# Unrolled expert loop with the gather right behind the scatter, 8 KB weight runs, and permuted rows and SwiGLU values

## Chip, cores and metric

The kernel runs on one core of a Trainium2 chip. The metric is the device time of one execution in microseconds (us), as the median of several timed runs; smaller is better. A profile is one execution recorded by the hardware. Its times come from the span between its first and its last instruction.

## What is computed

A two-layer backbone over 512 latent tokens and 256 context tokens of width 1024, in fp32. Layer 0 mixes tokens by a Mamba-2 scan and neighbourhood attention, layer 1 by grouped-query attention. After each mixer comes a mixture of 32 experts, which is what the change touches:

```python
xn2 = rmsnorm(h, norm2_g) * (1 + m4) + m3            # (T, 1024), T = 768 in layer 0, 512 in layer 1
s = sigmoid(xn2 @ router_w)                           # (T, 32); one group of 4, then the top 2 in it
for each expert e, over the tokens routed to it:
    hid = silu(x @ w_gate[e]) * (x @ w_up[e])         # w_gate, w_up: (1024, 512)
    y   = hid @ w_down[e]                             # w_down: (512, 1024)
f = weights[:, 0] * y_first + weights[:, 1] * y_second
h = h + m5 * f
```

The weights of one expert are 3 x 2 MB, so 32 experts are 201 MB a layer. They are read once each.

## The kernel before

**Stages.** The program is a row of stages, each a block with one instruction stream per engine and its own semaphores. `moe` calls them for a layer: `norm_stage` (rows normalised, modulated, written to the DRAM tensor `rows`, transposed into `xT` for the router), `router_stage` (choice of experts, a table `slots` with one list of token numbers and pair numbers per expert, of which the first 128 entries per expert are read back into `idxs`), `experts_stage` (one block of up to 128 rows per expert, all 32 experts), `more_blocks_stage` (only if an expert has over 128 rows; its engines read a flag and skip it otherwise) and `combine_stage`.

**One expert.** GpSimd (POOL) gathers its rows from `rows` into `xb` (L1499, an indirect DMA of 128 indices, of which those past the expert's count are out of bounds and move nothing). TensorE transposes them in eight 128x128 pieces (L1594, `turn_rows`). ScalarE copies the transposed rows to fp32r as a high part (L1648), VectorE subtracts for the low part (L1693). Every fp32 product is made as three fp32r products of high and low parts (`split_products`, L1466). So the weights are split as well: each 1 MB piece (half a matrix) is loaded by SyncE (L1452, `load_piece`), copied by ScalarE (L1643, `high`) and subtracted by VectorE (L1688, `low`). Gate and up take 24 products of 512 columns each, into PSUM banks 0 and 1. ScalarE makes SiLU (L1658), VectorE multiplies (L1707), TensorE transposes the hidden values in four pieces (L1620), they are split (L1674, L1711), and the down product takes 24 products into banks 2 and 3. ScalarE copies y (L1653), POOL scatters it to the DRAM tensor `pairs` (L1505).

**Buffers and waits.** There is one raw buffer, one high and one low buffer for each of `wg`, `wu`, `wd`, in two halves p with a semaphore each. A load of expert e+1 waits until the low part of expert e is made (`lo_ok`); a high part waits until the product that used the old one is done (`used`). There is one `xb`, one `yo`, one `hid`, and two sets of transposed rows.

**Order.** The order on each engine is written out by hand in `experts_stage`. `expert_loop` runs experts 0 and 1, then a hardware loop over pairs, then the last two. In each turn TensorE does up(e) (24 products), the first half of gate(e+1) (12), the transposes of hidden(e), the second half of gate(e+1) (12), `turn_rows(e+2)` and down(e) (24). SyncE loads, in turn, up(e+1), gate(e+2), down(e+1). ScalarE does the high parts of down(e), up(e+1) and gate(e+2) around hidden and rows, and copies y(e) last. The position of an expert's index list depends on the loop register, and POOL first copies the list into a fixed buffer, from which the indirect DMA takes it:

```python
for i, s, e in expert_loop(pool):
    if not is_last(e, 1):
        fetch(e + 2)                  # wait gather(e+1) landed, copy idxs (L1564), wait x_turned, gather
    wait_alone(k, pool, y_out, 16 * e)
    stage_index(1, ..., e)            # copy idxs (L1564)
    wait_alone(k, pool, y_ok, e + 1)
    scatter_rows(k, pool, T, r["yo"], r["idx"][1]).then_inc(y_out, 16)
```

**Layout of the contraction.** Row index `k * 128 + p` of the gate and up matrices lies on partition p (`"a (k p) n -> p (a k) n"`), so a partition reads one row, 2 KB, from each 128th row; for down it reads 4 KB.

Of the kernel before, what the change touches and what calls it, by code (L numbers as in the profile page):

```python
# [16 lines left out]
F32 = mybir.dt.float32  # L17
# [3 lines left out]
ALU = mybir.AluOpType  # L21
# [3 lines left out]
P = 128  # L25
# [208 lines left out]
def norm_stage(k, src, tiles, g_row, mod, xT, scratch, rows_out=None, out=None, prefetch=None,  # L234
               split=None):
# [27 lines left out]
    with k.stage() as block:  # L263
# [34 lines left out]
        def _(dve):  # L298
# [19 lines left out]
            for i, t in enumerate(tiles):  # L318
                cond = (0 if t < LT else 1) if mod else 0
                if i >= 2:  # L320
                    if turning:
                        dve.wait_ge(turned, i - 1)
                    if dst is not None:
                        dve.wait_ge(stored[i % 2], 16 * (i // 2))
                last = dve.scalar_tensor_tensor(out=xn[:, i % 2, :], in0=src(t), scalar=stat[:, 2, i:i + 1],  # L325
                                                in1=gains[:, cond, :], op0=ALU.mult, op1=ALU.mult)
                if mod:
                    link(last)
                    last = dve.tensor_tensor(xn[:, i % 2, :], xn[:, i % 2, :], shifts[:, cond, :], ALU.add)  # L329
# [925 lines left out]
def router_stage(k, T, r):  # L1255
# [191 lines left out]
def load_piece(k, layer, r, eng, n, p, e):  # L1447
# [5 lines left out]
                  w.rearrange("a (k p) n -> p (a k) n", p=P)[:, p * half:(p + 1) * half, :]).then_inc(r["w_in"][n][p], 16)  # L1453
# [16 lines left out]
def expert_loop(eng):  # L1470

    for e in (0, 1):
        yield 0, e, e
    with eng.Fori(1, NE // 2 - 1) as i:
        yield i, 0, 2 * i
        yield i, 1, 2 * i + 1
    for e in (NE - 2, NE - 1):
        yield NE // 2 - 1, e % 2, e


def wait_from(eng, sem, n):

    if not isinstance(n, int) or n > 0:
        eng.wait_ge(sem, n)


def wait_alone(k, eng, sem, n):

    wait_from(eng, sem, n)
    if not isinstance(n, int):
        eng.sem_inc(k.passed, 1)
# [13 lines left out]
def experts_stage(k, layer, T, r):  # L1509
# [3 lines left out]

# [11 lines left out]
    h_turned, hhi_ok, hT_ok, y_ok, idx_ok = (k.sem("hidden_T"), k.sem("hidden_T_high"), k.sem("hidden_T_low"),  # L1525
                                             k.sem("y_copied"), k.sem("idx_staged"))

    def is_last(e, ahead=0):
        return isinstance(e, int) and e + ahead >= NE - 1
# [8 lines left out]
    with k.stage() as block:  # L1538
        k.stage_sems += [s for n in KINDS for s in r["w_in"][n]]

        @block.sync
        def _(sp):
            def load(n, p, e):

                sp.wait_ge(lo_ok[n], 2 * e - 1 + p)
                load_piece(k, layer, r, sp, n, p, e)

            for p in range(2):
                load("wg", p, 1)
            for i, s, e in expert_loop(sp):  # L1550
                if not is_last(e):
                    for p in range(2):
                        load("wu", p, e + 1)
                    if not is_last(e, 1):
                        for p in range(2):
                            load("wg", p, e + 2)
                    for p in range(2):
                        load("wd", p, e + 1)

        @block.gpsimd  # L1560
        def _(pool):
            def stage_index(slot, count, e):
                at = r["idxs"][:, e, :] if isinstance(e, int) else r["idxs"][:, bass.ds(e, 1), :].rearrange("p a w -> p (a w)")
                pool.tensor_copy(r["idx"][slot], at).then_inc(idx_ok, 1)  # L1564
                wait_alone(k, pool, idx_ok, count)

            def fetch(e):

                wait_alone(k, pool, x_in, 16 * e)
                stage_index(0, e + 1 if isinstance(e, int) and e < 2 else 2 * e - 1, e)  # L1570
                wait_alone(k, pool, x_turned, e)
                gather_rows(k, pool, r["xb"], r["idx"][0]).then_inc(x_in, 16)


            pool.memset(r["xb"], 0.0).then_inc(cleared, 1)
            pool.wait_ge(cleared, 1)
            fetch(0)
            fetch(1)
            for i, s, e in expert_loop(pool):
                if not is_last(e, 1):  # L1580
                    fetch(e + 2)
# [568 lines left out]
```

## Time and profile before

| | |
|---|---|
| median of the timed runs | 3785.52 us (3 runs, 3775.52 to 3785.56) |
| profiled execution, span | 3802.1 us |
| PE busy, share of the span | 3031.2 us, 80% |
| DVE busy | 2034.8 us, 54% |
| ACT busy | 1569.4 us, 41% |
| POOL busy | 468.7 us, 12% |
| mean granted TensorE clock | 0.847 |
| DMA | 563.75 MB, mean 148 GB/s |

For the profiled execution no time but its span, from the first to the last instruction, is known; it lies 0.44% above the median of the timed runs. Busy time of PE is that of pipelined matmuls, so it says how long the engine had work, not how near it was to its peak. PE is the matmuls, PEld the weight loads beside them, DVE is VectorE, ACT ScalarE, POOL GpSimd, SP SyncE. A row with "[x <-R]" says that the engine sat idle for x us before it, ended by R.

### The profile page before, as it was taken

To read this page: it belongs to the slowest core of one execution; us is meant where nothing else is said; L and a number is where in the kernel's file an instruction comes from. 1 tells how busy PE (TensorE), PEld (TensorE's weight loads), DVE (VectorE), ACT (ScalarE), POOL (GpSimd) and SP (SyncE) were. 2 spreads that over 40 slices of the span, in tenths; PEclk is the share of its full clock that TensorE was granted. 3 is DMA by queue.
4 is the path that set the end of the run, shared out by engine and by line. 5 is a ranking of instruction groups with operands and counts; after the bars stand their busy time and mean duration, and the time that the engine had idled before them with its cause. 6 is when DMAs were issued, how large, how long until landed. Compare 5 with 4: busy or idle time off the path is not lost. (4 is left out here: it accounts for less than half of the span.)

```text
span 3802.1 us, 34498 instructions
## 1 busy us (share of the span) xinstructions
PE 3031.2 (80%) x12334; PEld 2194.5 (58%) x12334; DVE 2034.8 (54%) x2228; ACT 1569.4 (41%) x1825; POOL 468.7 (12%) x312
## 2 busy tenths in 40 slices
PE   7789997699888888648888888285998288888983
PEld 2277674488644445536676666273445267776763
DVE  6733536232245453246676767436553277777774
ACT  5522331211133332136666666222442166666663
POOL 0000001100000000012332232000000123332320
PEclk9888658799977778668999999695999589999996
DMA  8810001122110101338888887310001378888883
GB/s 310 312 46 6 1 1 44 44 67 62 42 20 16 19 15 45 131 120 297 281 308 299 292 300 275 142 45 12 1 1 40 130 274 311 295 300 307 309 296 116
DMA packets 295656, 563.75 MB, mean 148 GB/s; under 512 B 64867, under 2 KB 79563, under 8 KB 295499
## 3 DMA queue, kind: packets, MB, share of 16 engines
q1 hardware_dynamic: 276479, 541.31, 40.6%
q0 software_dynamic: 19072, 21.05, 1.6%
q8 instruction: 65, 1.06, 0.1%
q14 instruction: 40, 0.33, 0.0%
HBM read 566.99 MB, written 41.44 MB: 160 GB/s over the span
## 5 line engine op out<-in xcount | busy, mean ns | idle before, releaser
L1688 DVE TENSOR_TENSOR expert_parts<-expert_raw,expert_parts 128x2048 fp32r<-128x2048 f32 x384 | 868.1, 2289 | 236.4 <-ACT expert_parts L1643 236.4
L1466 PE MATMUL ps<-expert_parts,expert_rows_T 128*128 128x512 f32 x3072 | 751.4, 400 | 4.7 <-DVE expert_rows_T L1693 4.7
L1643 ACT ACTIVATE expert_parts<-expert_raw 128x2048 fp32r<-128x2048 f32 x384 | 712.4, 1906 | 84.6 <-PEq L132 84.6
L1466 PEld LDWEIGHTS ps<-expert_parts,expert_rows_T 128*128 128x128 f32 x3072 | 577.8, 190 | 141.4 <-DVE expert_rows_T L1693 5.5
L1466 PE MATMUL ps<-expert_parts,expert_hidden_T 128*128 128x512 f32 x1536 | 421.3, 436 | 2.9 <-issue 2.9
L1466 PEld LDWEIGHTS ps<-expert_parts,expert_hidden_T 128*128 128x128 f32 x1536 | 324.6, 215 | 75.4 <-issue 3.3
L1594 PE MATMUL ps<-const,expert_rows 128*128 128x128 f32 x512 | 85.3, 320 | 232.8 <-DMA expert_rows<-rows,misc 232.8
L1564 POOL COPY misc<-misc 128x2 int32 (+1 forms) x128 | 216.2, 1689 | 60.0 <-DMA pairs<-expert_rows,misc 45.0
L1128 PE MATMUL ps<-xt,work 128*128 128x512 f32 x384 | 219.7, 733 | 1.8 <-ACT xt L1170 1.8
L1594 PEld LDWEIGHTS ps<-const,expert_rows 128*128 128x128 f32 x512 | 67.1, 162 | 258.9 <-DMA expert_rows<-rows,misc 258.3
L347 PE MATMUL ps<-const,work 128*128 128x128 f32 x224 | 52.0, 410 | 184.5 <-DVE work L329 158.1
L1693 DVE TENSOR_TENSOR expert_rows_T<-ps,expert_rows_T 128x1024 fp32r<-128x1024 f32 x64 | 78.4, 1225 | 222.6 <-ACT expert_rows_T L1648 222.6
L1116 PE MATMUL ps<-const,misc 128*128 128x128 f32 x832 | 144.4, 315 | 60.3 <-ACT xt L1170 59.8
L1116 PEld LDWEIGHTS ps<-const,misc 128*128 128x128 f32 x832 | 111.8, 163 | 123.2 <-issue 103.7
L1505 POOL DMA_INDIRECT pairs<-expert_rows,misc x64 | 64.9, 1014 | 909.9 <-ACT expert_rows L1653 909.9
L1106 PE MATMUL ps<-work 64*128 64x512 f32 x256 | 166.0, 732 | 12.5 <-ACT misc L1151 10.1
L1648 ACT ACTIVATE expert_rows_T<-ps 128x1024 fp32r<-128x1024 f32 x64 | 65.6, 1026 | 242.5 <-PE ps L1594 242.5
L1315 POOL MEMSET work<- 128x384 int32 x2 | 0.8, 418 | 1289.1 <-issue 1289.1
L1128 PEld LDWEIGHTS ps<-xt,work 128*128 128x128 f32 x384 | 88.5, 239 | 122.4 <-issue 115.1
L347 PEld LDWEIGHTS ps<-const,work 128*128 128x128 f32 x224 | 42.0, 215 | 194.7 <-DVE work L329 166.5
L1196 DVE TENSOR_REDUCE misc<-ps 128x1 f32<-128x768 f32 (+1 forms) x96 | 74.6, 777 | 144.2 <-PE ps L1107 143.8
L1466 PE MATMUL ps<-mod_parts,cond_parts 128*2 128x512 f32 x576 | 137.6, 403 | 17.4 <-DVE mod_parts L482 17.4
(296 smaller groups left out, 4637.4 us busy)
## 6 DMA issues: line engine op xcount, KB each, us to landing
expert_raw<-in_moe_w_gate_dram SPq DMA_DIRECT2D x128, 1024.0 KB, 5.7
expert_raw<-in_moe_w_up_dram SPq DMA_DIRECT2D x128, 1024.0 KB, 7.2
expert_raw<-in_moe_w_down_dram SPq DMA_DIRECT2D x128, 1024.0 KB, 7.1
mod_raw<-in_w_mod_dram SPq DMA_DIRECT2D x48, 1024.0 KB, 5.9
naqkv_raw<-in_ab_w_in_dram SPq DMA_DIRECT2D x24, 512.0 KB, 3.5
work<-pairs SPq DMA_DIRECT2D x20, 512.0 KB, 8.8
work<-mods SPq DMA_DIRECT2D x16, 512.0 KB, 6.9
work<-rpb_flat SPq DMA_DIRECT2D x32, 224.0 KB, 6.2
```

The lines of the kernel that those rows point to most:

```text
L347: tr = pe.transpose(k.ps[:, 2 * (i % 2) + kk // 4, (kk % 4) * P:(kk % 4 + 1) * P], xn[:, i % 2, kk * P:(kk + 1) * P], k.ident)
L1106: pe.matmul(k.ps[:, 2 * (n % 2), :], qT(h, u), kT(h, 0, N_LAT), start=True, stop=True)
L1116: tr = pe.transpose(k.ps[:, 4 + kt // 4, (kt % 4) * P:(kt % 4 + 1) * P], prob_of(n)[:, kt * P:(kt + 1) * P], k.ident)
L1128: mm = pe.matmul(k.ps[:, 6 + i % 2, 0:src.shape[1]], vv(h, kt + (LT if is_ctx else 0)), src, start=(kt == 0), stop=(kt == keys - 1))
L1196: dve.tensor_reduce(s[:, 1:2], scores_ps(n), AX.X, ALU.max, negate=True).then_inc(mx_done, 1)
L1466: mm = pe.matmul(out, stat[a], move[b], start=(first and i == 0), stop=(last and i == 2))
L1564: pool.tensor_copy(r["idx"][slot], at).then_inc(idx_ok, 1)
L1594: tr = pe.transpose(k.ps[:, 4 + kk // 4, (kk % 4) * P:(kk % 4 + 1) * P], r["xb"][:, kk * P:(kk + 1) * P], k.ident)
L1643: act.activation(piece(r[n + "_hi"], p), piece(r[n], p), ACT.Copy).then_inc(hi_ok[n], 1)
L1648: act.activation(r["xT"][s][0], x_ps, ACT.Copy).then_inc(xhi_ok, 1)
L1688: dve.tensor_tensor(piece(r[n + "_lo"], p), piece(r[n], p), piece(r[n + "_hi"], p).bitcast(F32), ALU.subtract).then_inc(lo_ok[n], 1)
L1693: dve.tensor_tensor(r["xT"][s][1], x_ps, r["xT"][s][0].bitcast(F32), ALU.subtract).then_inc(xT_ok, 1)
```

## The change

Four things are changed together.

1. `experts_stage` is unrolled over all 32 experts, and the copies of index lists are gone: POOL passes `idxs[:, e, :]` straight to the indirect DMAs. It issues gather(e), then scatter(e-2), with the waits on `x_turned` and `y_ok` alone.
2. The order is another one. TensorE: gate(e+1), transposes of hidden(e), up(e+1), `turn_rows(e+2)`, down(e). ScalarE: y(e-1), high of down(e), first half of gate(e+2), hidden, SiLU(e+1), the other half and up(e+2) around the rows. VectorE to match. SyncE loads gate(e+2), down(e+1), up(e+2).
3. The contraction index is laid out as `p * 8 + k` (gate, up, router) and `p * 4 + k` (down), so that each partition reads one run of 8 KB per piece.
4. To match, the rows written by `norm_stage` are permuted (`interleaved=True`), and so are the hidden values: SiLU writes with a stride, and the product reads the up values with a stride. The transposes then find contiguous 128-column pieces.

```diff
@@ norm_stage
+                if interleaved:
+                    last = dve.scalar_tensor_tensor(out=xn[:, i % 2, :].rearrange("p (k q) -> p q k", k=KD),
+                                                    in0=src(t).rearrange("p (q k) -> p q k", k=KD),
+                                                    scalar=stat[:, 2, i:i + 1],
+                                                    in1=gains[:, cond, :].rearrange("p (q k) -> p q k", k=KD),
+                                                    op0=ALU.mult, op1=ALU.mult)
...
+                    if interleaved:
+                        x3 = xn[:, i % 2, :].rearrange("p (k q) -> p k q", k=KD)
+                        last = dve.tensor_tensor(x3, x3, shifts[:, cond, :].rearrange("p (q k) -> p k q", k=KD), ALU.add)
@@ router_stage
-            sp.dma_start(rw, io["router_w"].rearrange("(k p) e -> p k e", p=P)).then_inc(rw_in, 16)
+            sp.dma_start(rw, io["router_w"].rearrange("(p k) e -> p k e", p=P)).then_inc(rw_in, 16)
@@ load_piece
-                  w.rearrange("a (k p) n -> p (a k) n", p=P)[:, p * half:(p + 1) * half, :]).then_inc(r["w_in"][n][p], 16)
+                  w.rearrange("a (p k) n -> p (a k) n", p=P)[:, p * half:(p + 1) * half, :]).then_inc(r["w_in"][n][p], 16)
@@ experts_stage, SyncE
+            load("wg", 1)
+            load("wu", 1)
+            for e in range(NE):
+                if e + 2 < NE:
+                    load("wg", e + 2)
+                if e + 1 < NE:
+                    load("wd", e + 1)
+                if e + 2 < NE:
+                    load("wu", e + 2)
@@ experts_stage, POOL
-            fetch(0)
-            fetch(1)
-            for i, s, e in expert_loop(pool):
...
+            for e in range(NE + 2):
+                if e < NE:
+                    if e >= 1:
+                        pool.wait_ge(x_turned, e)
+                    gather_rows(k, pool, r["xb"], r["idxs"][:, e, :]).then_inc(x_in, 16)
+                if e >= 2:
+                    pool.wait_ge(y_ok, e - 1)
+                    scatter_rows(k, pool, T, r["yo"], r["idxs"][:, e - 2, :]).then_inc(y_out, 16)
             pool.wait_ge(y_out, 16 * NE)
@@ experts_stage, TensorE
+            gate_up("wu", 0)
+            for e in range(NE):
+                if e + 1 < NE:
                     pe.wait_ge(silu_ok, e + 1)
                     pe.wait_ge(xT_ok, e + 2)
-                    gate_up("wg", 0, 1 - s, e + 1)
+                    gate_up("wg", e + 1)
                 pe.wait_ge(hid_ok, e + 1)
                 for kk in range(DE // P):
                     tr = pe.transpose(k.ps[:, 6, kk * P:(kk + 1) * P], r["hid"][:, kk * P:(kk + 1) * P], k.ident)
                 tr.then_inc(h_turned, 1)
-                if not is_last(e):
-                    gate_up("wg", 1, 1 - s, e + 1)
-                if not is_last(e, 1):
+                if e + 1 < NE:
+                    gate_up("wu", e + 1)
+                if e + 2 < NE:
                     turn_rows(e + 2)
@@ experts_stage, ScalarE
+                act.activation(r["hid"].rearrange("p (k q) -> p q k", k=DE // P),
+                               k.ps[:, 0, :].rearrange("p (q k) -> p q k", k=DE // P), ACT.Silu).then_inc(silu_ok, 1)
...
+            for e in range(NE):
+                if e >= 1:
+                    copy_y(e - 1)
                 for p in range(2):
                     high("wd", p, e)
+                if e + 2 < NE:
+                    high("wg", 0, e + 2)
                 act.wait_ge(h_turned, e + 1)
                 act.activation(r["hT"][0], h_ps, ACT.Copy).then_inc(hhi_ok, 1)
+                if e + 1 < NE:
                     silu(e + 1)
+                if e + 2 < NE:
+                    high("wg", 1, e + 2)
+                    high("wu", 0, e + 2)
+                    high_rows_T(e + 2)
+                    high("wu", 1, e + 2)
+            copy_y(NE - 1)
@@ experts_stage, VectorE
+            def hidden(e):
+                dve.wait_ge(silu_ok, e + 1)
+                dve.wait_ge(used["wu"], 2 * e + 2)
+                hid = r["hid"].rearrange("p (k q) -> p k q", k=DE // P)
+                dve.tensor_tensor(hid, hid, k.ps[:, 1, :].rearrange("p (q k) -> p k q", k=DE // P), ALU.mult)\
+                    .then_inc(hid_ok, 1)
...
                 for p in range(2):
                     low("wd", p, e)
+                if e + 2 < NE:
+                    low("wg", 0, e + 2)
                 dve.wait_ge(hhi_ok, e + 1)
                 dve.tensor_tensor(r["hT"][1], h_ps, r["hT"][0].bitcast(F32), ALU.subtract).then_inc(hT_ok, 1)
+                if e + 2 < NE:
+                    low("wg", 1, e + 2)
+                    low("wu", 0, e + 2)
+                if e + 1 < NE:
+                    hidden(e + 1)
+                if e + 2 < NE:
+                    low_rows_T(e + 2)
+                    low("wu", 1, e + 2)
@@ moe
-               k.rw[:, 0:8 * D], rows_out=k.rows, prefetch=first_expert)
+               k.rw[:, 0:8 * D], rows_out=k.rows, prefetch=first_expert, interleaved=True)
```

## Rows read from the trace of the kernel before

**Rows 1.** First line of the profile's page
```profile
span 3802.1 us, 34498 instructions
```
**Rows 2.** One line's instructions (L1505), over the expert stage of layer 0
```profile
L1505 POOL DMA_INDIRECT pairs<-expert_rows,misc x32: 969/1013/1019, 1711.4 to 2403.5; - x32
```
**Rows 3.** Timeline of one turn, layer 1: start us, us, what, idle before
```profile
3581.90 8.57 PE L1466 MATMUL ps<-expert_parts,expert_rows_T 128*128 128x512 f32 x36
...
3584.00 1.02 POOL L1505 DMA_INDIRECT pairs<-expert_rows,misc  x1 [13.88 <-ACT expert_rows L1653]
...
3585.02 2.27 POOL L1564 COPY misc<-misc 128x2 int32 x1
...
3588.24 2.13 POOL L1499 DMA_INDIRECT expert_rows<-rows,misc  x1 [0.95 <-POOL misc L1564]
...
3590.66 3.04 PE L1466 MATMUL ps<-expert_parts,expert_rows_T 128*128 128x512 f32 x12
...
3595.22 1.09 PE L1594 MATMUL ps<-const,expert_rows 128*128 128x128 f32 x8 [1.51 <-DMA expert_rows<-rows,misc]
...
3596.07 5.72 PE L1466 MATMUL ps<-expert_parts,expert_hidden_T 128*128 128x512 f32 x24
...
3601.63 8.56 PE L1466 MATMUL ps<-expert_parts,expert_rows_T 128*128 128x512 f32 x36
```
**Rows 4.** Timeline of the turn before that one
```profile
3573.88 1.09 PE L1594 MATMUL ps<-const,expert_rows 128*128 128x128 f32 x8 [2.44 <-DMA expert_rows<-rows,misc]
...
3574.73 7.33 PE L1466 MATMUL ps<-expert_parts,expert_hidden_T 128*128 128x512 f32 x24
```
**Rows 5.** Busy time by stretch, with PEclk, for the two down products
```profile
3573.90:3582.00 8.10, 8.10 (x33) 6.67 (x34) 5.36 (x3) 4.63 (x3) 0.00 (x0) 0.79 0.62 233
3595.20:3601.80 6.60, 6.58 (x33) 5.61 (x34) 4.28 (x4) 4.63 (x3) 0.00 (x0) 1.00 0.69 265
```
**Rows 6.** Chain of waits on PE, layer 0, then layer 1
```profile
PE ps L1594 <- DMA expert_rows<-rows,misc: 86.1, 27, 4.2
...
PE ps L1594 <- DMA expert_rows<-rows,misc: 70.5, 27, 3.4
```
**Rows 7.** Busy time by stretch: PE, PEld, DVE, ACT, POOL, PEclk, DMA, GB/s
```profile
1711.40:2403.50 692.10, 593.33 (x2556) 475.29 (x2554) 477.29 (x271) 421.81 (x301) 199.37 (x121) 0.94 0.80 283
3085.30:3750.60 665.30, 584.21 (x2556) 468.63 (x2554) 477.25 (x271) 421.84 (x301) 199.49 (x120) 0.95 0.80 289
```
**Rows 8.** Waits of 20 to 240 us: weight loads on PE, modulation stage
```profile
PEld ps L1466 <- issue: 75.0, 482, 0.3
```
**Rows 9.** Two of the costliest groups of the page: busy, mean ns | idle before
```profile
L1688 DVE TENSOR_TENSOR expert_parts<-expert_raw,expert_parts 128x2048 fp32r<-128x2048 f32 x384 | 868.1, 2289 | 236.4 <-ACT expert_parts L1643 236.4
...
L1643 ACT ACTIVATE expert_parts<-expert_raw 128x2048 fp32r<-128x2048 f32 x384 | 712.4, 1906 | 84.6 <-PEq L132 84.6
```
**Rows 10.** The gather's line (L1499), all 64: issue to landing
```profile
DMA to landing us min/median/max: 3.3/8.3/9.5
```
**Rows 11.** Two weight loads of one turn (L1452), each with its landing
```profile
L1452 SPq DMA_DIRECT2D expert_raw<-in_moe_w_gate_dram x1: 373/373/373, 3601.7 to 3601.7; - x1
...
DMA to landing us min/median/max: 5.1/5.1/5.1
...
L1452 SPq DMA_DIRECT2D expert_raw<-in_moe_w_up_dram x1: 373/373/373, 3615.6 to 3615.6; - x1
...
DMA to landing us min/median/max: 6.8/6.8/6.8
```
**Rows 12.** DMA rate in 40 slices of 20 to 200 us (modulation stage)
```profile
GB/s 12 88 371 274 350 370 379 375 370 372 370 389 366 377 374 364 394 372 371 344 389 387 361 374 380 365 386 367 375 409 408 102 22 98 320 383 250 0 0 0
```
**Rows 13.** Timeline of the router: a strided and a contiguous read on DVE
```profile
1617.05 0.49 DVE L1379 TENSOR_REDUCE work<-work 128x24 f32<-128x192 f32 x1
...
1636.59 0.35 DVE L1401 TENSOR_REDUCE work<-work 128x6 f32<-128x192 f32 x1
```
**Rows 14.** Groups of instructions on DVE in the norm stage, layer 0
```profile
L325 DVE SCALAR_TENSOR_TENSOR work<-stream,misc,work 128x1024 f32<-128x1024 f32 x6 | 7.7, 1281 | 9.3 <-DMA rows<-work 9.2
```

More of the change, by code:

```diff
@@ L234, in norm_stage @@
 def norm_stage(k, src, tiles, g_row, mod, xT, scratch, rows_out=None, out=None, prefetch=None,
-               split=None):
+               split=None, interleaved=False):
     nc = k.nc
@@ L1467, in split_products @@
     return mm
[L1470 to L1484, printed above, removed]
 def wait_alone(k, eng, sem, n):
-    wait_from(eng, sem, n)
+    eng.wait_ge(sem, n)
     if not isinstance(n, int):
@@ L1524, in experts_stage @@
                                                 k.sem("gate_silu"), k.sem("hidden"))
[L1525 to L1529, printed above, removed]
+    h_turned, hhi_ok, hT_ok, y_ok = k.sem("hidden_T"), k.sem("hidden_T_high"), k.sem("hidden_T_low"), k.sem("y_copied")
     def piece(ap, p):
@@ L1542, in _, with load @@
         def _(sp):
[L1543 to L1550, printed above, removed]
-                if not is_last(e):
-                    for p in range(2):
-                        load("wu", p, e + 1)
-                    if not is_last(e, 1):
[L1555 to L1558, printed above, removed]
+            def load(n, e):
+                for p in range(2):
+                    sp.wait_ge(lo_ok[n], 2 * e - 1 + p)
+                    load_piece(k, layer, r, sp, n, p, e)
@@ L1567, in fetch @@
[L1567 to L1572, printed above, removed]
             pool.memset(r["xb"], 0.0).then_inc(cleared, 1)
             pool.wait_ge(cleared, 1)
-            fetch(0)
-            fetch(1)
-            for i, s, e in expert_loop(pool):
-                if not is_last(e, 1):
-                    fetch(e + 2)
-                wait_alone(k, pool, y_out, 16 * e)
-                stage_index(1, NE + e + 1 if is_last(e, 1) else 2 * e + 4, e)
-                wait_alone(k, pool, y_ok, e + 1)
-                scatter_rows(k, pool, T, r["yo"], r["idx"][1]).then_inc(y_out, 16)
+            for e in range(NE + 2):
[6 more added lines that the diff above has]
+                    scatter_rows(k, pool, T, r["yo"], r["idxs"][:, e - 2, :]).then_inc(y_out, 16)
@@ L1695, in _ @@
             low("wg", 0, 0)
-            low_rows_T(0, 0)
+            low_rows_T(0)
             for n, p, e in (("wg", 1, 0), ("wu", 0, 0), ("wu", 1, 0)):
                 low(n, p, e)
-            low_rows_T(1, 1)
-            for p in range(2):
-                low("wg", p, 1)
-            for i, s, e in expert_loop(dve):
+            low_rows_T(1)
+            for n in ("wg", "wu"):
+                for p in range(2):
+                    low(n, p, 1)
+                    if n == "wg" and p == 1:
+                        hidden(0)
@@ L1703, in _ @@
+            for e in range(NE):
                 for p in range(2):
                     low("wd", p, e)
-                dve.wait_ge(silu_ok, e + 1)
-                dve.wait_ge(used["wu"], 2 * e + 2)
-                dve.tensor_tensor(r["hid"], r["hid"], k.ps[:, 1, :], ALU.mult).then_inc(hid_ok, 1)
-                if not is_last(e):
-                    low("wu", 0, e + 1)
+                if e + 2 < NE:
+                    low("wg", 0, e + 2)
                 dve.wait_ge(hhi_ok, e + 1)
                 dve.tensor_tensor(r["hT"][1], h_ps, r["hT"][0].bitcast(F32), ALU.subtract).then_inc(hT_ok, 1)
-                if not is_last(e):
-                    low("wu", 1, e + 1)
@@ L1714, in _ @@
-                if not is_last(e, 1):
-                    low_rows_T(s, e + 2)
-                    for p in range(2):
-                        low("wg", p, e + 2)
+                if e + 2 < NE:
[6 more added lines that the diff above has]
+                    low("wu", 1, e + 2)
 def more_blocks_stage(k, layer, T, r):
```

81 lines of the change are left out of this document (34 added, 47 removed).

## The prediction, on record before the changed kernel ran

> **What bounds the kernel now.** I read the page first: the span is 3802.1 us [rows 1], and its forty slices show two long stretches in which TensorE, VectorE, ScalarE and DMA are all busy, the two expert stages. From the first to the last of its 32 scatters the stage of layer 0 lasts 692.1 us [rows 2], that of layer 1, counted in the same way, 665.3 us [rows 7]; together they are 36% of the span, with 31 turns each. The reader is to see there that the mean turn takes 22.3 us in layer 0 and 21.5 us in layer 1.
>
> The timeline of one turn then says what a turn is made of [rows 3]. TensorE goes through 36 products, four transposes, 12 products, eight transposes of the gathered rows and the 24 down products. From 3581.90 to 3601.63 that is 19.73 us, of which 1.51 us is a wait, and the row names the gather as what ended it. So TensorE alone needs 19.73 - 1.51 = 18.22 us a turn. The wait is usually longer: 86.1 us over 27 turns, 3.19 us each, in layer 0, and 70.5 us over 27, 2.61 us each, in layer 1 [rows 6]. No other wait of TensorE is of that size. It also has a second price. After a wait of 2.44 us the 24 down products took 7.33 us against 5.72 us after the short one [rows 3, 4], and the granted clock of that stretch was 0.79 against 1.00 [rows 5], so part of it ran at the lower of the two levels. A long wait thus costs about 1.6 us more than itself.
>
> The last two turns of a stage have no rows to turn, so they need 18.22 - 1.09 = 17.13 us [rows 3]. The other 29 turns average (692.1 - 34.3) / 29 = 22.68 us in layer 0 and (665.3 - 34.3) / 29 = 21.76 us in layer 1 [rows 2, 7]. The distance to 18.22 us is 4.46 and 3.54 us, of which the waits are 3.19 and 2.61 and the clock is most of the rest.
>
> The other engines have room. VectorE is busy 477.29 / 31 = 15.4 us a turn, ScalarE 421.81 / 31 = 13.6 us [rows 7]. DMA is the near one: in one turn the first weight load lands at 3601.7 + 5.1 = 3606.8 and the sixth at 3615.6 + 6.8 = 3622.4 [rows 11], five loads of 1 MB in 15.6 us, 3.12 us each with the gather and scatter among them. Six are 18.7 us.
>
> **The POOL queue.** Its order is scatter, copy of the next index, gather. The scatter ends at 3585.02, the copy takes 2.27 us, a pause of 0.95 follows, and the gather starts at 3588.24 [rows 3], 3.22 us after the scatter. TensorE starts on its rows 6.98 us after that. The change deletes the copies and the waits about them. The gather still follows the scatter of three experts before, so it can't move ahead of that, but it starts up to 3.2 us sooner; I take 3.0, leaving a short pause. In this turn TensorE was ready at 3595.22 - 1.51 = 3593.71 and would find the rows at 3592.2 instead of 3595.2. The mean wait falls from 3.19 to about 0.2 us in layer 0 and from 2.61 to nothing in layer 1, and with it the loss of clock. Bounds: all of the wait stays (below), none stays (18.22 us a turn).
>
> **The new order on TensorE, ScalarE, VectorE.** Nothing is added to TensorE: the same 72 products and 12 transposes. The up product of expert e+1 now stands ahead of the down product of e. Counted from the end of a down product, the gate products take to 5.7 us, the hidden transposes to 6.3, the up products to 12.0. Today the same stretch is 36 plus 12 products, so the rows are due at the same place. In front of that, ScalarE now copies y first (it does so today too, without delay, since it is idle there), then makes six weight pieces of 1.91 us [rows 9]. Its last chain begins when the eight transposes are done, at 12.0 + 0.9 = 12.9 us: the copy of the new rows (half a piece, 1.0 us) and the last up piece end at 15.8 us, 2.4 us before the turn's end at 18.2. VectorE has 2.29 us a piece [rows 9]; the low part of the new rows (half a piece, 1.2 us) waits for the hidden product and ends near 16.8 us, 1.4 us before TensorE asks for it. I cost the order at nothing; its cover is this slack, and if it is gone the price is up to 1 us a turn.
>
> **Strided values.** The SiLU write, the hidden product and the two norm operations are now strided. The nearest rows are a reduce of 192 elements that reads with a stride, 0.49 us, against a contiguous one, 0.35 us [rows 13]: 0.73 ns an element more. For 512 elements that is 0.37 us on ScalarE and on VectorE, inside their slack (nothing, at most 0.4 us a turn). In the norm stages there are 12 such operations of 1024 elements in layer 0, the first of each pair now 1.28 us [rows 14], and 8 in layer 1. At 0.75 us more each that is 15 us at most and nothing at least. Part lies behind the wait for the stored rows, 9.3 us in layer 0 [rows 14]. I take half, +7 us. The router weights come in longer runs, at nothing.
>
> **8 KB runs.** Gate and up rows are read in runs of 2 KB today, down rows in 4 KB. The modulation stage, also 2 KB runs and nothing else, holds about 375 GB/s [rows 12], 2.8 us a load; the 3.12 us contain the row traffic. No row here shows 8 KB runs. Below, they change nothing (3.12 us); above, I let them remove the row traffic's share and a tenth more (2.5 us, 15 us a turn). I take no gain, as the nearest row is the same transfer. Then six loads are 18.7 us, and DMA and TensorE bound the turn together. The Trainium skill, DMA: Bandwidth & Descriptors, section Bandwidth, has 425 GB/s for a 16 MB transfer; by that a load would be an estimated 2.5 us, TensorE would bound alone, and no stretch here sustains it.
>
> **Unrolling.** It removes the loops and their register arithmetic, which hide behind other work, and adds straight-line code to fetch. In the modulation stage, straight-line under a saturated DMA, TensorE's longest wait for issue is 0.3 us [rows 8]. I cost it at nothing; 0.3 us a turn at most.
>
> **The sum.** A turn is the larger of 18.7 (DMA) and 18.4 (TensorE with the rest of its wait), plus 0.3 us since the two rarely fit exactly: 19.0 us. Layer 0 saves 29 x (22.68 - 19.0) = 107 us, layer 1 29 x (21.76 - 19.0) = 80 us. With +7 for the norms the kernel gains 180 us: the profiled execution goes from 3802.1 to 3622 us. The median of the timed runs, 3785.52, is 0.44% lower than that span, so it goes to about 3605 us.
>
> **Rivals.** (a) The loads get cheaper and the gather is never late: 18.3 us a turn, saving 29 x (4.38 + 3.46) = 227, less 7, so 3565 us. For it: the DMA rate that 2 KB runs reach leaves room; against: nothing here shows more. 25%.
> (b) The gather stays partly late, because the loads now leave DMA fewer pauses: a gather takes 3.3 us to land at best and 8.3 us at the median [rows 10], so traffic adds up to 5.0 us. At 20.5 us a turn the saving is 29 x (2.18 + 1.26) = 100, less 7: 3690 us. 20%.
> (c) The other side, slower: the gather's descriptors take turns with the loads', and each of these is now 8 KB. Traffic adds about 3.9 us to the landing (5.0 less some 1.1 us by which the gather of that turn, 2.13 us, is longer than the scatter's 1.02 [rows 3]). If longer runs double that for the gather, and for the scatter that now stands directly before it in its queue, it lands up to 2 x 3.9 - 3.0 = 4.8 us later than today; DMA is then less full, so I price it at 2.0 us a turn: 58 x 2.0 + 7 = +123, 3908 us. It decides once the added delay passes the 3.0 us gained. For it: landings differ by 5 us with traffic. Against: at 3590.37 the gather is issued, and lands after about what the loads already under way need, whatever their runs. 8%. The Trainium skill, DMA: Bandwidth & Descriptors, section Queues, rings and completion order, says an engine alternates between queues packet by packet; by that longer packets would lengthen the gather's turn, which is this rival. The spread of landings fits that and does not prove it.
> (d) The change does not do what it says: strided 8 KB reads are slower, 3.6 us a load, 21.6 us a turn. It gives 29 x (1.08 + 0.16) - 7 = 29 us, about 3757 us, or no gain at 3.8 us. 5%.
> The forecast, 18.7 to 19.6 us a turn, has 42%.
>
> **Range and chances.** From 3555 us (18.2 us a turn, no cost in the norms) to 3725 us (21 us a turn and 12 us in the norms) leaves out (c), most of (d) and the worst of (b). A change of 0.3%, 11 us, is what a measurement of this kernel can tell. Faster 0.88, within it 0.03, slower 0.09.
>
> **What would show it.** Right: POOL has scatter and gather back to back and no copy; TensorE's wait for expert_rows is under 0.5 us; the down products take 5.7 us; the granted clock of the stages is near 1.00; scatters are 19.0 us apart. A landing time above 8.3 us shows (b) or (c); six loads well under 18 us of DMA show (a). Wrong by another cause: TensorE waits for expert_parts or negb, which would mean that the order on ScalarE or VectorE has no slack; or norm operations of 2 us and more.

## The result, and the profile after

The changed kernel takes 3804.28 us, the median of 14 runs (3794.89 to 3812.28), against 3786.44 us for the kernel before in 14 runs beside them (3775.52 to 3803.55). The ratio is 1.0042 [1.0027, 1.0057], so it is slower by 0.4%, where the forecast was 180 us faster and its range ended at 3725. The profiled execution agrees: its span went from 3802.1 [rows 1] to 3805.8 us.

First the lines of the page after: the span, then three groups with count, busy time, mean ns, and the idle time before them with what ended it.

```profile
span 3805.8 us, 31892 instructions
...
L1664 DVE TENSOR_TENSOR expert_parts<-expert_raw,expert_parts 128x2048 fp32r<-128x2048 f32 x384 | 864.8, 2286 | 434.7 <-ACT expert_parts L1613 432.2
...
L1613 ACT ACTIVATE expert_parts<-expert_raw 128x2048 fp32r<-128x2048 f32 x384 | 727.1, 1916 | 465.4 <-DMA expert_raw<-in_moe_w_up_dram 327.7
...
L1493 POOL DMA_INDIRECT expert_rows<-rows,misc x64 | 120.3, 1879 | 55.4 <-PE ps L1564 35.9
```

The weight pieces take as long as before, 1916 and 2286 ns against 1906 and 2289 [rows 9]. What is new is the idle time ahead of them. ScalarE's went from 84.6 to 465.4 us, of which 327.7 us end with the load of an up matrix. The lines are L1613 for L1643 (high part), L1664 for L1688 (low part), L1493 for L1499 (gather), L1499 for L1505 (scatter).

The scatters of layer 0 and the windows of both stages, which answer to [rows 2] and [rows 7]:

```profile
L1499 POOL DMA_INDIRECT pairs<-expert_rows,misc x32: 976/2727/2733, 1722.3 to 2395.7; - x32
```
```profile
1722.30:2395.70 673.40, 580.73 (x2540) 464.93 (x2539) 469.73 (x269) 427.82 (x299) 137.79 (x61) 0.95 0.74 289
3086.00:3755.00 669.00, 581.18 (x2540) 465.18 (x2539) 470.02 (x269) 428.07 (x299) 133.44 (x60) 0.95 0.73 285
```

By the sum of the prediction, a turn now takes (673.4 - 34.3) / 29 = 22.04 us in layer 0 and (669.0 - 34.3) / 29 = 21.89 in layer 1, where 19.0 was forecast and 22.68 and 21.76 stood before. The two stages together became 15.0 us shorter, and the rest of the kernel 18.7 us longer. In that rest the norms took 8.5 us more (below) and the stretches from the router's first product to the first scatter 12.5 us more (127.4 us for 120.1 in layer 0, 108.0 for 102.9 in layer 1), for which the forecast had no term; all else was 2.3 us shorter.

Now the waits of 1760 to 2400 us (engine, line, what it waited for; us in total, times, longest), and one row of the same view for layer 1:

```profile
DVE expert_parts L1664 <- ACT expert_parts L1613: 180.7, 57, 7.6
ACT expert_parts L1613 <- DMA expert_raw<-in_moe_w_up_dram: 151.4, 28, 6.5
PEld ps L1477 <- issue: 99.7, 29, 7.9
PE ps L1477 <- issue: 80.9, 28, 4.0
...
POOL expert_rows L1493 <- issue: 8.3, 27, 0.3
```
```profile
PE ps L1564 <- DMA expert_rows<-rows,misc: 0.4, 1, 0.4
```

The wait that the change was to remove is gone: TensorE waited 86.1 and 70.5 us for gathered rows [rows 6]; now that wait is absent in layer 0 and is 0.4 us, once, in layer 1. In its place TensorE waits 80.9 us over 28 turns, 2.9 us each, ahead of its gate products. The view calls it "issue", which names no cause. The timeline does.

One turn of layer 0 (start us, us, what, idle before):

```profile
2005.97 0.68 DVE L1675 TENSOR_TENSOR negb<-negb,ps 128x512 f32<-128x512 f32 x1
...
2007.70 9.10 DVE L1664 TENSOR_TENSOR expert_parts<-expert_raw,expert_parts 128x2048 fp32r<-128x2048 f32 x4
...
2007.88 7.38 PE L1477 MATMUL ps<-expert_parts,expert_rows_T 128*128 128x512 f32 x24 [3.98 <-issue]
2008.14 2.73 POOL L1499 DMA_INDIRECT pairs<-expert_rows,misc  x1 [17.30 <-ACT expert_rows L1624]
2011.18 1.90 POOL L1493 DMA_INDIRECT expert_rows<-rows,misc  x1 [0.31 <-issue]
2012.21 2.53 SPq L1463 DMA_DIRECT2D expert_raw<-in_moe_w_down_dram  x2
...
2014.78 0.91 SPq L1463 DMA_DIRECT2D expert_raw<-in_moe_w_up_dram  x2
...
2017.12 1.94 ACT L1613 ACTIVATE expert_parts<-expert_raw 128x2048 fp32r<-128x2048 f32 x1
...
2021.94 5.74 PE L1477 MATMUL ps<-expert_parts,expert_hidden_T 128*128 128x512 f32 x24
2024.19 1.92 ACT L1613 ACTIVATE expert_parts<-expert_raw 128x2048 fp32r<-128x2048 f32 x1 [5.13 <-DMA expert_raw<-in_moe_w_up_dram]
2026.01 1.00 ACT L1618 ACTIVATE expert_rows_T<-ps 128x1024 fp32r<-128x1024 f32 x1
2026.14 2.29 DVE L1664 TENSOR_TENSOR expert_parts<-expert_raw,expert_parts 128x2048 fp32r<-128x2048 f32 x1 [4.75 <-ACT expert_parts L1613]
...
2028.95 1.22 DVE L1669 TENSOR_TENSOR expert_rows_T<-ps,expert_rows_T 128x1024 fp32r<-128x1024 f32 x1
...
2030.27 2.11 PE L1477 MATMUL ps<-expert_parts,expert_rows_T 128*128 128x512 f32 x8 [2.59 <-issue]
```

Read it from the end. TensorE starts the gate products at 2030.27, 0.10 us after VectorE ended the low part of the new rows (2028.95 + 1.22 = 2030.17). That operation stood in VectorE's queue behind the low part of an up piece (2026.14), whose high part ScalarE made at 2024.19 after waiting 5.13 us for the load. ScalarE's copy of the new rows (2026.01) stood behind that piece too, although its rows had been turned by 2022.2.

Why is the load late? SyncE issued it at 2014.78. The first half of its buffer had been free since 2006.05, when the low part of the up piece of the expert before ended (2003.76 + 2.29; hidden follows it at 2005.97). But SyncE's queue is in order and the new order puts the load of down(e+1) first. This waits until VectorE has made the low part of down(e), the second of the four pieces that begin at 2007.70; its end is the issue at 2012.21. So this free half stayed unused for 8.7 us. Meanwhile DMA had little to do from 2007 to 2013 us (the row shows 2005 to 2032 us in 40 slices of 0.675 us):

```profile
GB/s 413 449 352 121 49 36 0 0 0 98 134 12 194 267 364 437 376 286 316 352 340 364 413 449 401 425 401 461 437 401 437 401 461 437 413 413 267 85 12 0
```

Then down, up and gate loads were under way together. The two up loads (the row of the issues, then the line of landings) landed 9.4 and 11.4 us after their issue, where it was 6.8 [rows 11]:

```profile
L1463 SPq DMA_DIRECT2D expert_raw<-in_moe_w_up_dram x2: 430/430/431, 2014.8 to 2015.3; - x2
...
DMA to landing us min/median/max: 9.4/10.4/11.4
```

So the first up piece landed at 2024.2, and the chain went on to TensorE. The lower clock came with the new wait: the 24 gate products after it took 7.38 us at a granted clock of 0.77, the up products later in that turn 5.86 at 1.00.

### The profile page after: what moved, and what is told of

It is laid out like the page before. It is cut to its first block and busy times, and to the rows that moved or that the text cites. A ratio compares the mean times of both kernels' runs of the same rounds, so it can differ in the third digit from the quotient of the medians.

```text
span 3805.8 us, 31892 instructions
## 1 busy us (share of the span) xinstructions
PE 3020.0 (79%) x12326; PEld 2185.7 (57%) x12334; DVE 2039.3 (54%) x2228; ACT 1590.0 (42%) x1825; POOL 338.5 (9%) x184
## 5 line engine op out<-in xcount | busy, mean ns | idle before, releaser
L1664 DVE TENSOR_TENSOR expert_parts<-expert_raw,expert_parts 128x2048 fp32r<-128x2048 f32 x384 | 864.8, 2286 | 434.7 <-ACT expert_parts L1613 432.2
L1477 PE MATMUL ps<-expert_parts,expert_rows_T 128*128 128x512 f32 x3072 | 805.9, 421 | 180.0 <-issue 173.3
L1613 ACT ACTIVATE expert_parts<-expert_raw 128x2048 fp32r<-128x2048 f32 x384 | 727.1, 1916 | 465.4 <-DMA expert_raw<-in_moe_w_up_dram 327.7
L1477 PEld LDWEIGHTS ps<-expert_parts,expert_rows_T 128*128 128x128 f32 x3072 | 609.7, 202 | 348.7 <-issue 196.9
L1477 PE MATMUL ps<-expert_parts,expert_hidden_T 128*128 128x512 f32 x1536 | 372.0, 398 | 19.7 <-DVE expert_hidden_T L1694 19.7
L1477 PEld LDWEIGHTS ps<-expert_parts,expert_hidden_T 128*128 128x128 f32 x1536 | 288.2, 191 | 79.5 <-issue 15.7
L1499 POOL DMA_INDIRECT pairs<-expert_rows,misc x64 | 162.0, 2532 | 1119.0 <-ACT expert_rows L1624 1119.0
L1181 ACT ACTIVATE xt<-ps 128x768 f32<-128x768 f32 x128 | 103.0, 805 | 83.4 <-PE ps L1127 82.5
L1477 PE MATMUL ps<-x_high,naqkv_parts 128*128 128x256 f32 (+1 forms) x512 | 125.6, 337 | 4.1 <-DVE naqkv_parts L493 4.1
L1200 DVE TENSOR_REDUCE misc<-ps 128x1 f32<-128x256 f32 x64 | 27.0, 422 | 188.0 <-PE ps L1118 187.8
L1493 POOL DMA_INDIRECT expert_rows<-rows,misc x64 | 120.3, 1879 | 55.4 <-PE ps L1564 35.9
L493 DVE TENSOR_TENSOR mod_parts<-mod_raw,mod_parts 128x2048 fp32r<-128x2048 f32 x48 | 109.9, 2292 | 27.3 <-DMA results<-in_b_mod_dram 14.6
## 6 DMA issues: line engine op xcount, KB each, us to landing
expert_raw<-in_moe_w_gate_dram SPq DMA_DIRECT2D x128, 1024.0 KB, 11.4
```

The costliest lines, as they stand in the source:

```text
L493: dve.tensor_tensor(slot(low_ring, c), slot(raw_ring, c), slot(high_ring, c).bitcast(F32), ALU.subtract).then_inc(lo_ok, 1)
L1181: act.activation(dst, src, ACT.Copy).then_inc(pt_ok, 1)
L1477: mm = pe.matmul(out, stat[a], move[b], start=(first and i == 0), stop=(last and i == 2))
L1493: return pool.indirect_dma_start(out=dst, out_offset=None, in_=k.rows, in_offset=bass.IndirectOffsetOnAxis(ap=idx[:, 0:1], axis=0), bounds ...
L1499: return pool.indirect_dma_start(out=k.pairs, out_offset=bass.IndirectOffsetOnAxis(ap=idx[:, 1:2], axis=0), in_=src, in_offset=None, bound ...
L1613: act.activation(piece(r[n + "_hi"], p), piece(r[n], p), ACT.Copy).then_inc(hi_ok[n], 1)
```

## Experiments

Two explanations stood against each other: the order of SyncE's queue holds the up loads back; or longer runs or unrolling cost what the gather gained. Layer 0's stage is given as its first to last scatter. Differences in us are those of medians. The kernel before, run beside each group of experiments, had medians of 3786 to 3803 us, so a difference between groups is uncertain by some 10 us; the ratios, each to the kernel before beside it, are free of that.

**1. The load of up ahead of that of down** in the changed kernel.

```diff
@@ experts_stage, SyncE
-                if e + 1 < NE:
-                    load("wd", e + 1)
                 if e + 2 < NE:
                     load("wu", e + 2)
+                if e + 1 < NE:
+                    load("wd", e + 1)
```


> The changed kernel with one edit: SyncE issues the loads of up(e+2) ahead of those of down(e+1). Theory (queue): in the changed kernel the up loads stand in SyncE's queue behind the down loads, which wait for the low part of down(e); so up(e+2) lands 16 us into a turn of 22.3 us, ScalarE waits 5 to 6.5 us for it, and the copy of the new rows stands behind that wait. Then this edit removes that wait, TensorE's wait before the gate products falls under 1 us and a turn goes from 22.3 to about 18.7 us: 58 x 3.5 = 200 us less, 3805.8 to about 3605 us. Rival (fetch): the idle time before the gate products, shown as issue, is fetch of the unrolled code; then the time stays at 3805 within 15 us. Rival (gather): the row traffic takes the place, a turn stays above 21 us.

Measured: 3637.66 us, ratio 0.9584 [0.9542, 0.9627]. Layer 0's stage fell from 673.4 to 603.2 us, (603.2 - 34.3) / 29 = 19.6 us a turn. Two exchanged loads gave back 167 us, 4.6% by the ratios. ScalarE no longer waits for up loads. The expected time, 3605 us, was missed by 33 us, since a wait for the gather returns, 2.1 us a time (waits of 1800 to 2300 us):

```profile
ACT expert_rows_T L1618 <- PE ps L1564: 59.3, 25, 5.8
PEld ps L1564 <- DMA expert_rows<-rows,misc: 34.2, 16, 4.0
PE ps L1564 <- DMA expert_rows<-rows,misc: 27.7, 13, 3.6
```

**2. The rows ahead of the late load**, SyncE's order as changed. If the up load stays late, the new rows need not stand behind it.

```diff
@@ experts_stage, ScalarE
-                    high("wu", 0, e + 2)
                     high_rows_T(e + 2)
+                    high("wu", 0, e + 2)
@@ experts_stage, VectorE
-                    low("wu", 0, e + 2)
                 ...
                     low_rows_T(e + 2)
+                    low("wu", 0, e + 2)
```


> The changed kernel with another edit: ScalarE copies the new rows ahead of the first high part of up(e+2), VectorE makes their low part ahead of the low part of up(e+2); the loads stay in their order. Theory (queue): the up load may land late, since its product is not due before 6 us into the next turn; TensorE's wait goes, a turn takes 18.5 to 19.5 us, about 3610 to 3660 us in all. Rival (load chain): the load of up is itself the bound, through the low part of down and the loads behind it; then a turn stays above 21 us and the time above 3740 us. Rival (fetch): no change, 3805 us.

Measured: 3735.88 us, ratio 0.9841 [0.9794, 0.9889]; stage 639.2 us. This lies in none of the expected ranges, between 3660 and 3740. It recovers 68 of the 167 us, so a part of the loss came by way of the rows that stood behind the late load. The rest didn't: with the rows first, the order of the two loads is still worth 65 us (experiment 10). ScalarE still waits for up loads, and TensorE now waits for the gather:

```profile
ACT expert_parts L1613 <- DMA expert_raw<-in_moe_w_up_dram: 83.3, 45, 3.9
...
PE ps L1564 <- DMA expert_rows<-rows,misc: 47.7, 21, 3.4
```

**3. Only the early gather**: the kernel before, unrolled, with the POOL order of the change; order and layout of before.

```diff
@@ experts_stage, POOL (kernel before)
-                if not is_last(e, 1):
-                    fetch(e + 2)
-                wait_alone(k, pool, y_out, 16 * e)
-                stage_index(1, ..., e)
...
+                    gather_rows(k, pool, r["xb"], r["idxs"][:, e, :]).then_inc(x_in, 16)
+                if e >= 2:
+                    pool.wait_ge(y_ok, e - 1)
+                    scatter_rows(k, pool, T, r["yo"], r["idxs"][:, e - 2, :]).then_inc(y_out, 16)
```


> The kernel before, unrolled and with POOL's part of the changed kernel (no index copies, gather right behind the scatter); order on the other engines, the 2 to 4 KB runs and the layout as before. This is the forecast's mechanism alone. Theory (the forecast's): the gather lands 3 us sooner, TensorE's wait falls from 3.2 and 2.6 us to under 0.5 us, turns of 18.7 to 19.3 us with DMA near its bound, 3605 to 3640 us. Rival (another wait takes its place at once): with DMA at 3.1 us a load, the loads or the split of the weights hold TensorE, turns above 20.5 us, 3700 us and more.

Measured: 3610.31 us, ratio 0.9516 [0.9473, 0.9558]; stages 586.1 and 579.7 us, so turns of 19.03 and 18.81 us. The forecast mechanism alone gives the forecast time, within 5 us. The wait for the gather shrinks but stays: 19.8 us over 23 turns after 1760 us, about 0.7 us a turn, where 0.2 was forecast. A turn of it (TensorE), and its windows, where PEclk is 0.99:

```profile
2001.46 8.56 PE L1466 MATMUL ps<-expert_parts,expert_rows_T 128*128 128x512 f32 x36
2009.86 0.60 PE L1601 MATMUL ps<-const,negb 128*128 128x128 f32 x4
2010.21 3.06 PE L1466 MATMUL ps<-expert_parts,expert_rows_T 128*128 128x512 f32 x12
2014.23 1.09 PE L1575 MATMUL ps<-const,expert_rows 128*128 128x128 f32 x8 [0.96 <-DMA expert_rows<-rows,misc]
2015.08 5.73 PE L1466 MATMUL ps<-expert_parts,expert_hidden_T 128*128 128x512 f32 x24
2020.64 1.56 PE L1466 MATMUL ps<-expert_parts,expert_rows_T 128*128 128x512 f32 x6
```
```profile
1701.10:2287.20 586.10, 558.38 (x2557) 448.47 (x2555) 477.17 (x272) 421.99 (x301) 115.49 (x60) 0.99 0.92 335
2967.40:3547.10 579.70, 557.93 (x2557) 448.30 (x2555) 477.22 (x272) 421.98 (x301) 115.22 (x61) 0.99 0.93 332
```

From 2001.46 to 2020.64 it is 19.18 us, with 0.96 us of wait and every product at its fast time.

**4. Only the unrolling.**

```diff
@@ expert_loop (kernel before)
-    for e in (0, 1):
-        yield 0, e, e
-    with eng.Fori(1, NE // 2 - 1) as i:
...
+    for e in range(NE):
+        yield e // 2, e % 2, e
```


> The kernel before with the expert loop unrolled and nothing else: the index copies, their waits and the order stay. Theory: the loop costs nothing, 3786 us within 15 us. Rival (part of the gain of the early gather came from the unrolling): below 3740 us. Rival (fetch of straight-line code costs): above 3810 us.

Measured: 3786.49 us, ratio 0.9965 [0.9941, 0.999]. At most a small gain; unrolling is not what was lost.

**5. Only the 8 KB runs**, with the permuted rows and values, in the kernel before.

```diff
@@ load_piece (kernel before)
-                  w.rearrange("a (k p) n -> p (a k) n", p=P)[...]
+                  w.rearrange("a (p k) n -> p (a k) n", p=P)[...]
@@ norm_stage, router_stage, SiLU and hidden product: as in the change
```


> The kernel before with the 8 KB layout alone (permuted rows and hidden values, the loop, the index copies and the order as before). Loads take 2.45 us each in the changed kernel's trace against 3.1 before. Theory (row traffic drains sooner): the gather, issued while two loads are under way, lands 1 to 1.5 us sooner, a turn falls by 1.5 to 2.5 us with the clock, less 14 us in the norm stages: 3690 to 3740 us. Rival (long descriptors hold the gather up): a gather lands 1 to 4 us later, turns get longer, 3850 to 4000 us. Rival (nothing hangs on it): +14 us.

Measured: 3882.97 us, ratio 1.0244 [1.0195, 1.0293], 92 us slower; stages 724.9 and 710.3 us. A gain was expected (3690 to 3740 us), and the rival's range (3850 to 4000) held the result. The gather lands later: 8.2/9.5/10.4 us (min, median, max of 29 in layer 0) against 7.8/8.6/9.5 before. Before, then this kernel:

```profile
L1499 POOL DMA_INDIRECT expert_rows<-rows,misc x29: 2133/2140/2322, 1715.5 to 2349.3; - x29
...
DMA to landing us min/median/max: 7.8/8.6/9.5
```
```profile
L1510 POOL DMA_INDIRECT expert_rows<-rows,misc x29: 2134/2139/2322, 1703.8 to 2368.9; - x29
...
DMA to landing us min/median/max: 8.2/9.5/10.4
```

**6. The changed kernel with its layout undone** (short runs, rows and values not permuted): the inverse of experiment 5's edit, on the changed kernel.

> The changed kernel with the layout undone: 2 and 4 KB runs, no permuted rows or hidden values; unrolled, early gather and new order kept. Theory (queue): loads of 3.1 us instead of 2.45 us stand ahead of the up load, so it lands about 2 us later and each turn gets some 2 us longer than the 22 us of the changed kernel, less 14 us in the norm stages: 3880 to 3930 us. Rival (long descriptors hold everything up): the short runs save more than they cost, 3700 us or less. Rival (runs don't matter): 3790 us.

Measured: 3804.45 us, ratio 1.0016 [0.9996, 1.0036]; stage 680.0 us. It was expected at 3880 to 3930 if the load rate were the bound. It was not: in the turn looked at, DMA still has some 5 us with little to do. The total doesn't change measurably, and two small differences stand behind that in the profiles: the stages are 6.6 and 6.5 us longer than in the changed kernel, 0.2 us a turn where some 2 had been expected of slower loads, and the norms are quicker, by 5.0 us in layer 0. The wait of ScalarE for up loads stays (1800 to 2300 us):

```profile
ACT expert_parts L1613 <- DMA expert_raw<-in_moe_w_up_dram: 133.9, 22, 7.3
```

**7. Experiment 3 with the 8 KB layout.**

> Old order, unrolled, early gather, with the 8 KB layout. Against the same with short runs (3610 us). Theory (long descriptors delay the row DMAs): the gather lands 1.5 to 2 us later than with short runs, TensorE waits for it again, 60 to 110 us more plus the 14 us of the norm stages: 3680 to 3740 us. Rival (the permuted values cost, not the runs): the 14 us of the norm stages alone, 3625 us. Rival (faster loads win): below 3600 us.

Measured: 3675.14 us, ratio 0.9685 [0.965, 0.9721], 65 us above experiment 3 and 5 us below the expected range. The median landing is 10.0 us against 9.2, the longest 11.8 against 10.2.

**8. Experiment 1 with the layout undone.**

> New order with the up loads ahead of the down loads, early gather, short runs and no permutation. Against the same with 8 KB runs (3638 us). Theory (both mended): the row waits of the long descriptors go and 14 us of the norm stages, 3580 to 3615 us. Rival (loads of 3.1 us now bound a turn at 18.7 us and more): 3620 to 3680 us.

Measured: 3587.04 us, ratio 0.9445 [0.9413, 0.9476], the fastest of all: 51 us below experiment 1, 217 below the changed kernel. It is also 23 us (0.7% by the ratios) below experiment 3, which has the old order and the same layout: with its loads put right, the new order is no loss. The stages are 573.1 and 563.2 us, 18.6 and 18.2 us a turn, as short as the 18.22 that the prediction gave TensorE alone. Layer 0's stage, with PEclk 0.99:

```profile
1714.30:2287.40 573.10, 550.83 (x2533) 444.49 (x2531) 465.06 (x268) 411.54 (x299) 115.56 (x60) 0.99 0.93 339
```

The same two loads, in a turn from 2002.33 to 2021.65:

```profile
2002.33 1.03 PE L1564 MATMUL ps<-const,expert_rows 128*128 128x128 f32 x8
...
2005.46 4.30 SPq L1463 DMA_DIRECT2D expert_raw<-in_moe_w_up_dram  x2
...
2010.69 1.01 POOL L1499 DMA_INDIRECT pairs<-expert_rows,misc  x1 [13.77 <-ACT expert_rows L1624]
2011.73 6.70 DVE L1663 TENSOR_TENSOR expert_parts<-expert_raw,expert_parts 128x2048 fp32r<-128x2048 f32 x3 [2.36 <-ACT expert_parts L1613]
2012.01 2.90 POOL L1493 DMA_INDIRECT expert_rows<-rows,misc  x1 [0.31 <-issue]
...
2014.05 2.57 SPq L1463 DMA_DIRECT2D expert_raw<-in_moe_w_down_dram  x2
```

Each load leaves when its buffer is free, the first up piece 8.6 us ahead of the first down piece, and DMA has no empty slice in this turn.

**9. Short descriptors with the permuted layout**: experiment 1, but the two pieces of a matrix take every other row, so a run is 2 KB (down: 4 KB) again.

```diff
-   ...rearrange("a (p k) n -> p (a k) n", p=P)[:, p * half:(p + 1) * half, :]
+   ...rearrange("a (p k) n -> p (a k) n", p=P)[:, p::2, :]
```


> New order with the up loads first (3638 us with 8 KB runs, 3587 us without the layout), permuted rows and hidden values kept; but each load takes every other row of a partition's block, so that its runs are 2 KB (gate, up) and 4 KB (down) again, and TensorE takes the matching pieces of rows and hidden values. Theory (long descriptors delay the row DMAs): the row waits go, only the norm stages' cost of some 10 us is left, 3595 to 3610 us. Rival (the permuted values cost: strided SiLU and hidden product, norms): 3630 to 3645 us, as with 8 KB runs.

Measured: 3614.03 us, ratio 0.9505 [0.9478, 0.9531], just above the expected 3595 to 3610. Of the 51 us between experiments 1 and 8, 24 went with the length of the runs alone (30 by the ratios). In layer 0 the longest gather landing fell from 12.0 to 9.9 us, and the median didn't (9.2 and 9.3). The other 27 us stay with the permutation, and by the profiles they lie inside the stages (586.0 against 573.1 us, 577.1 against 563.2). TensorE's waits for the gather of 1800 to 2280 us are 19.5 us there against 10.7 in experiment 8; which part of the permutation causes that wasn't separated.

**10 and 11. Both orders at once**, experiments 1 and 2 together, with 8 KB runs and then with short ones.

> The changed kernel (8 KB runs) with both edits: up loads ahead of down loads, and rows ahead of the up pieces on ScalarE and VectorE. Theory: one edit already removed the wait for the up load, so the second adds nothing: 3625 to 3645 us against 3638 us. Rival (ScalarE still waits ahead of the rows): below 3615 us.

> The same two edits with short runs and no permutation. Theory: the edit on ScalarE adds nothing here either: 3580 to 3595 us against 3587 us. Rival: the rows' low part, due before the next gate products, gains slack and the rest of the waits goes: below 3575 us.

Measured: 3670.65 us, ratio 0.9656 [0.9629, 0.9684], and 3611.87 us, ratio 0.9494 [0.9466, 0.9522]. Both missed what was expected (3625 to 3645, and 3580 to 3595). Against experiment 2, which has the same rows first, the up load first is worth 65 us. Rows first, worth 68 us while the up loads are late, costs 33 and 25 us (0.7% and 0.5% by the ratios) once they aren't. The waits for the gather of 1800 to 2280 us are 40.1 and 20.4 us. In the timeline of experiment 11 the low part of the up piece, and so the next up load, comes later: the two loads leave at 2012.8 and 2015.0 us, shortly before the gather at 2016.2, where experiment 8 has them at 2005.5 and 2009.4 and the gather at 2012.0. That this delays the gather is argued from the timeline, not shown by a run.

## Why the prediction was wrong

**The failed step** is "the new order on TensorE, ScalarE, VectorE", costed at nothing with a price of up to 1 us a turn. It counted ScalarE's and VectorE's work as if every weight piece were there when its turn came, and it named only their slack as cover. The diff also changes SyncE's order; that queue was not walked. There a load waits for the low part of down(e), with a load behind it whose buffer is free. In the turn shown ScalarE waited 5.13 us, and 6.50 us in the turn before; about 2.9 us a turn reached TensorE, plus the clock. The size follows from experiments 1 and 8 against the kernels that differ from them in those two loads alone: 3804.28 - 3637.66 = 167 us with long runs, 3804.45 - 3587.04 = 217 us with short ones, 2.9 and 3.7 us a turn over 58 turns.

**The gather** held as a mechanism. The copies are gone, the gather follows 0.31 us behind the scatter, the wait of TensorE for expert_rows is gone, and experiment 3 has 19.03 and 18.81 us a turn for a forecast of 19.0, at 3610.31 us for a forecast of 3605. In the changed kernel itself this gain was turned into the new wait. That 19.0 was met so closely is in part luck. It was added up from DMA's 18.7 us, which is refuted below, and 0.3. TensorE's 18.22 us and the 0.7 that experiment 3 still waits make 18.9. The wait left was sized too small, at 0.2: the gather's own instruction grew by 0.76 us, to 2.90, and its median landing from 8.6 to 9.2 us.

**DMA as near bound** was read too high at 3.12 us a load. The loads of the turn shown landed at 2021.7, 2024.2, 2026.7 and 2029.0, 2.4 us apart, and experiment 8 has turns of 18.2 us in layer 1, so that a short-run load takes at most 3.03 us with all row traffic. The 15.6 us from which the 3.12 was worked out also held the time that loads waited to be issued. As in the failed step, the loads were seen as a rate, not as an order.

**8 KB runs**, costed at nothing, with a gain as the rival (a). They do move bytes a little faster in a burst (401 to 461 GB/s above, where the longest burst of experiment 6 has 401 to 418). Yet the layout, runs and permutation together, costs time where the gather is near the path: 92 us in the order before, 65 with the early gather, 51 with the up load first; nothing measurable in the total behind the new wait. Of the 51, the runs alone were 24. Rival (c) had the direction, a gather held up by 8 KB pieces, and oversized it: the median landing grew by 0.4 to 0.9 us, the longest by up to 1.9, not by 3.9. The Trainium skill, DMA: Bandwidth & Descriptors, section Queues, rings and completion order, has an engine alternate between queues packet by packet; experiment 9, in which the runs alone were cut and the longest landing went from 12.0 to 9.9 us, agrees with it in direction; that engines alternate so isn't shown by a run.

**Norms**: +7 us forecast. The strided operations take 1986 and 2005 ns, 0.70 and 0.78 us more than the 1281 of [rows 14] and the 1224 of its partner (the price used was 0.75). The stretch from the first norm operation to the router's first product grew from 32.6 to 37.3 us in layer 0 and from 27.1 to 30.9 in layer 1, 8.5 us in all. The groups after, 1550 to 1600 us:

```profile
L338 DVE TENSOR_TENSOR work<-work 128x1024 f32<-128x1024 f32 x6 | 12.0, 2005 | 0.2
L326 DVE SCALAR_TENSOR_TENSOR work<-stream,misc,work 128x1024 f32<-128x1024 f32 x6 | 11.9, 1986 | 5.5 <-DMA rows<-work 5.5
```

**SiLU** takes 0.53 us more with its strided write (0.60 to 1.13 us), where 0.37 was taken; the hidden product, which reads PSUM with a stride, takes no longer (0.68 both times). **Unrolling** at nothing: right.

The last paragraph of the prediction named, as what would make it wrong, a wait of TensorE for expert_parts or negb. TensorE's wait was for the low part of expert_rows_T instead; expert_parts is where ScalarE waits for the load and VectorE for ScalarE, and the cause lies a queue further back, on SyncE.

## What to carry to other kernels

When the order of in-order queues changes, walk every queue, that of the engine that only issues loads too: for each load write down when its buffer comes free and what stands ahead of it, and put the load whose buffer frees first at the front. A wait removed from the critical engine is worth its time only if no other queue hands it a new one; try each part of a combined change alone, since here one part was worth 180 us and another took it all. Before taking long runs for the loads, look at the small transfers between them: here the loads got a little faster and the gather's latest landings later, and that cost more than it gave.

## What the runs showed of the hardware

- The indirect DMA instruction on POOL, which reads its index list from SBUF, is not of fixed length. The scatter takes 1.01 us where VectorE idles (2010.69 in experiment 8), and 2.73 us in the changed kernel (2008.14), where VectorE's subtractions run; the gather takes 2.90 us where a subtraction began 0.28 us before it. In these cases with VectorE busy, and for the gather after that scatter (2011.18), it ends 0.9 us after a subtraction does: 2010.87 after 2009.98, 2013.08 after about 2012.2, 2014.91 after 2014.0. The Trainium skill, SBUF — State Buffer, section Who interferes with whom, says that a VectorE instruction with two SBUF inputs contends with a GpSimd instruction that reads SBUF; these rows agree. The early gather still gained, but its instruction grew from 2.14 to 2.90 us in experiment 3.
- The 24 products after a wait of 3.98 us took 7.38 us at a granted clock of 0.77, and those after none 5.86 at 1.00, as before [rows 3 to 5]; in a stage without long waits the granted clock is 0.99 throughout (experiment 3).
